# The opening of the first attention: three loads taken in another place of the DMA queue, and the output products in another order

## The edit

In the projection's queue, the load of the sample's query and key columns is issued ahead of the store of chunk 24, and TensorE turns its first two rows after the second third of chunk 25, no longer after the first. Ahead of the last chunk's store the queue now issues the keys of block 2 and the values of block 1. The sample's value columns and the first sample's cached values are loaded at steps 1 and 3 instead of -3. Block 2 is split one step later, and the queries of blocks 2 and 3 are loaded one step later each than the rest of their pattern gave, which puts them behind the key stores. The output tiles run in the order 2, 3, 0, 4, 1, 5, 6, 7, with accumulator banks by place in that order, and VectorE adds a tile's square two places later, not one.

```diff
@@ proj_a
                     if not aux_first and n in (25, 26):
-                        sample_rows_pe(eng, NT * (n - 25) + t)
+                        for job in {(25, 0): [], (25, 1): [0, 1]}.get((n, t), [NT * (n - 25) + t]):
+                            sample_rows_pe(eng, job)
@@ proj_a_sp
+                if n == 24:
+                    sample_cols_sp(sp)
+                if n == A_CHUNKS - 1:
+                    attn_a_loads(sp, 2, "k")
+                    second_values_sp(sp)
                 store_chunk(sp, CH + n, n % 2, scratch[n])
                 if n == 24:
-                    sample_cols_sp(sp)
                     conv_tables_sp(sp)
@@
-        AOUT_ORDER = [2, 3, 0, 1, 4, 5, 6, 7]
+        AOUT_ORDER = [2, 3, 0, 4, 1, 5, 6, 7]
@@ aout_pe
-                mm = aout_part_pe(pe, n, acc_set(n), AHEAD_K if n < 4 else 0, 4, n not in (2, 3), True)
+                mm = aout_part_pe(pe, n, acc_set(p), AHEAD_K if n < 4 else 0, 4, n not in (2, 3), True)
@@ aout_dve
-                    v.wait_ge(res_full, (1, 2, 3, None, 4, None, 5)[p])
-                add_to_h(v, n, n % 2)
-                if p:
-                    square_dve(v, 1, p - 1)
+                    v.wait_ge(res_full, (1, 2, 3, 4, None, None, 5)[p])
+                add_to_h(v, n, p % 2)
+                if p >= 2:
+                    square_dve(v, 1, p - 2)
                 if p >= 6:
                     split_lo_dve(v, 1, p - 6)
+            square_dve(v, 1, KC - 2)
@@ split_at
-            return first_a(x) - (7, 7, 8)[x % NG]
+            return first_a(x) - (7 if x == 2 else (7, 7, 8)[x % NG])
@@
+        def second_values_sp(sp):
+            sp.wait_ge(w_used, U_AOUT)
+            sp.wait_ge(stored[0], 16 * 15)
+            sp.dma_start(raw_a(1, "v"), rows_in_scratch(2, 1)).then_inc(DA.v_in[1], 16)
@@ attn_a_sp
-                for x in range(1, A_GRP):
-                    if k == (first_a(x - 1) + 1 if x > 1 else -3):
-                        if x > 1:
-                            wait_job(sp, ("v", x - 1, 1))
-                        else:
-                            sp.wait_ge(w_used, U_AOUT)
+                for x in range(2, A_GRP):
+                    if k == first_a(x - 1) + 1:
+                        wait_job(sp, ("v", x - 1, 1))
                         sp.dma_start(raw_a(x, "v"), rows_in_scratch(2, x)).then_inc(DA.v_in[1], 16)
...
-                if k == -3:
+                if k == 1:
                     for n in range(2):
                         sp.wait_ge(stored[n], 16 * A_CHUNKS // 2)
                     sp.dma_start(s_vcols, scratch[24:A_CHUNKS, :, SEQ:T].rearrange("c p t -> p c t")).then_inc(ZA.cols, 16)
                 for n in range(NS):
-                    if k == (6 + 3 * n if n else -3):
+                    if k == (6 + 3 * n if n else 3):
                         sample_values_sp(sp, n)
...
                 for x in splitting(k + 2):
-                    if x > 1:
+                    if x > 2:
                         attn_a_loads(sp, x, "k")
-                for x in splitting(k + 1):
-                    if x > 1:
+                for x in range(2, A_GRP):
+                    if k == split_at(x) - (0 if x < 4 else 1):
                         attn_a_loads(sp, x, "q")
```

## The program it belongs to

```
qkv = rms_norm(h) @ w_in               # 36 chunks of 128 columns: 12 q, 12 k, 12 v
for g, (window, dil) in enumerate(((128, 1), (512, 4), (2048, 16))):   # 8 heads of 64 in each group
    q, k = rope(rms_norm(q)), rope(rms_norm(k))
    o[g], lse[g] = causal attention of the prompt within window, every dil-th key
    the sample tokens attend to cached keys and values instead
o = sum over g of o[g] * softmax(lse)[g]
h = h + o @ w_out                      # 8 output tiles of 128 columns
...                                    # rms_norm, ConvFFN, then layer 1
```

## Baseline

| | |
|---|---|
| median of three runs | 2800.3 us (2798.81 to 2800.91) |
| profiled execution | 2800.26 us, span 2798.5 us |
| TensorE (PE) busy | 2671.3 us, 95% |
| VectorE (DVE) busy | 1777.8 us, 64% |
| ScalarE (ACT) busy | 985.8 us, 35% |
| chain that ended last | PE 83%, DVE 7%, issue 5%, ACT 3%, DMA 1% |
| mean granted TensorE clock | 0.967 of full speed |

### One profiled run, no edit

One profiled execution on the slowest core, in us unless ns is written; L12 is line 12 of the kernel. 1 busy time (PEld: TensorE's weight loads), 2 busy tenths in 40 slices (PEclk: granted clock), 3 DMA queues, 4 the chain that ended last, 5 costly groups with the idle time before them and its releaser, 6 DMA issues.

```text
span 2798.5 us, 45971 instructions
## 1 busy us (share of the span) xinstructions
PE 2671.3 (95%) x17542; PEld 2614.9 (93%) x17542; DVE 1777.8 (64%) x2807; ACT 985.8 (35%) x1868; POOL 720.5 (26%) x348
## 2 busy tenths in 40 slices
PE   7999999799999999999999979798999999999998
PEld 6999989799889999999999969798999999999998
DVE  6778736355656666666666868892356666666665
ACT  5666632466523111111111346781221112221112
POOL 2111112234322222222222252461222222222220
PEclk9999999887899999999999989898999999999999
DMA  3222257455343443444344113443533343344442
GB/s 118 85 82 75 76 153 241 143 152 154 100 105 77 88 87 89 84 92 84 93 80 88 47 39 91 151 159 107 122 88 87 87 87 87 87 87 87 87 88 71
DMA packets 226898, 279.91 MB, mean 100 GB/s; under 512 B 29922, under 2 KB 198250, under 8 KB 224706
## 3 DMA queue, kind: packets, MB, share of 16 engines
q1 hardware_dynamic: 226786, 278.41, 39.3%
HBM read 242.10 MB, written 125.67 MB: 131 GB/s over the span
## 4 chain that ended last, share of the span: by engine, by line
PE 83%; DVE 7%; issue 5%; ACT 3%; DMA 1%; SPq 0%; POOL 0%; DVEq 0%; ACTq 0%
PE acc L370 23%; PE acc L372 22%; PE acc L371 22%; PE aux L2026 2%; PE aux L2519 2%; PE acc L1950 2%; PE acc L1993 1%; PE aux L857 1%; PE aux L856 1%; PE acc L2506 1%; DVE arena L1444 1%; PE acc L2489 1%; DVE arena L1463 1%; DVE f_lo L1465 1%; PE acc L1984 1%
## 5 line engine op out<-in xcount | busy, mean ns | idle before, releaser
L370 PE MATMUL acc<-xh,w_hi 128*128 128x344 f32 x3504 | 1132.4, 323 | 23.8 <-DVE xl L756 7.1
L372 PE MATMUL acc<-xh,w_lo 128*128 128x344 f32 x3504 | 1124.7, 321 | 0.0
L371 PE MATMUL acc<-xl,w_hi 128*128 128x344 f32 x3504 | 1124.7, 321 | 0.0
L345 POOL TENSOR_TENSOR w_lo<-w_raw,w_hi 128x1024 fp32r<-128x1024 f32 x190 | 492.2, 2596 | 1745.3 <-ACT w_hi L335 1745.2
L370 PEld LDWEIGHTS acc<-xh,w_hi 128*128 128x128 f32 x3504 | 663.7, 189 | 29.7 <-issue 13.9
L372 PEld LDWEIGHTS acc<-xh,w_lo 128*128 128x128 f32 x3504 | 663.5, 189 | 0.0
L371 PEld LDWEIGHTS acc<-xl,w_hi 128*128 128x128 f32 x3504 | 663.3, 189 | 0.2
L1110 DVE TENSOR_TENSOR hT<-hT,acc 128x1032 f32<-128x1032 f32 x192 | 235.9, 1230 | 409.1 <-PE acc L372 405.2
L335 ACT CAST w_hi<-w_raw 128x1024 fp32r<-128x1024 f32 x190 | 197.6, 1050 | 559.3 <-PE acc L372 517.1
L370 PE MATMUL acc<-f_hi,w_hi 128*128 128x344 f32 x1056 | 341.1, 323 | 19.9 <-DVE f_lo L1465 15.6
L372 PE MATMUL acc<-f_hi,w_lo 128*128 128x344 f32 x1056 | 338.7, 321 | 0.0
(11 more groups left out here) (335 smaller groups left out, 3136.7 us busy)
## 6 DMA issues: line engine op xcount, KB each, us to landing
out_a_w_sample<-in_cache_a_kv_w SPq DMA_DIRECT2D x23, 2848.0 KB
w_raw<-in_ffn_w_up SPq DMA_DIRECT2D x88, 512.0 KB, 3.8
scratch<-arena SPq DMA_DIRECT2D x46, 516.0 KB, 3.1
w_raw<-in_ffn_w_down SPq DMA_DIRECT2D x44, 512.0 KB, 3.6
w_raw<-in_a_w_in SPq DMA_DIRECT2D x36, 512.0 KB, 4.3
out_a_w_sample<-in_cache_a_kv_w SPq DMA_DIRECT2D x8, 2044.0 KB
w_hi<-scratch SPq DMA_DIRECT2D x17, 512.0 KB, 4.0
w_lo<-scratch SPq DMA_DIRECT2D x16, 512.0 KB, 5.8
```

Of the source, the lines that this page charges most:

```text
L345: pool.tensor_tensor(w_lo[:, slot, :], w_raw[:, slot, :], w_hi[:, slot, :].bitcast(F32), ALU.subtract).then_inc(lo_ready, 1)
L370: pe.matmul(out, whi, ahi, start=first, stop=False)
L371: pe.matmul(out, whi, alo, start=False, stop=False)
L372: return pe.matmul(out, wlo, ahi, start=False, stop=last)
```

## Timing with the edit

New time over old: 0.9926, so faster.

The changed kernel takes 2779.82 us in the median of three runs (2778.31 to 2782.22), against 2800.3 us before: a ratio of 0.9926, 95% interval 0.9911 to 0.994. The forecast was 2785 us with a range of 2777 to 2794, faster.

What follows compares the result with a forecast made beforehand. TensorE was taken to set the time nearly everywhere, so the change is worth the idle time it removes there. The terms 4.6 + 9.3 + 2 - 1 made about 15 us: 2785 us, range 2777 to 2794.

Steps and rivals of the forecast that it cites:

- The sample columns: TensorE's 6.64 us idle for the sample columns: rows wanted about 3.8 us later, about 2 us left, 4.6 us gone.
- 2 us of clock: Matmuls after the idle stretches run at a granted clock near half (0.54); fewer gaps give 2 us back.
- The opening: Attention's opening: early block 2 keys, key stores ahead of queries; of 13.3 us idle about 4 stay, 9.3 us saved.
- the 6.91 us wait: Opening: TensorE idles until 526.6 us for block 2's keys, issued at 519.39; issuing at about 513.5 should remove most.
- the 3.35 us behind it: Opening: TensorE's wait on ScalarE, held up behind block 2's late keys; most should go with earlier keys.
- the 3.03 us: Opening: TensorE's wait on a key store's buffer, the store issued behind queries; most should go with stores first.
- The forecast loss in the output tiles: Output tiles: the 3.42 us wait returns before tile 5; one square more behind the last addition loses 1 us.
- The way to a slower time: Loads crowd, blocks 2 and 3's late queries hold ScalarE, output wait grows about 5 us: 2806 us; slower: 0.04.

## Looking back

### Why the prediction was right, and where its terms were off

The change makes the kernel 20.5 us faster (2800.3 to 2779.82 us; ratio 0.9926, 0.9911 to 0.994). The forecast was about 15 us faster, 2785 us, and its range held the time. The cause is that TensorE, which sets the time, stopped waiting at two places: for the sample columns (6.85 us) and in the opening of the first attention (12.34 us). The larger of the two is mainly the order of one DMA queue: with only the queries of blocks 2 and 3 put back ahead of the key stores, 11.14 of the 12.34 us were lost and the kernel took 2790.54 us.

**The sample columns: forecast 4.6 us, measured 6.85.** The forecast said that their load would go out no earlier, that about 2 us of the 6.64 us wait would stay, and that the later use does the work. The load did go out at the same time (378.42 us, before 378.71) and the wait fell by 5.23 us, to 1.41. Most of the rest is what follows a gap. The 6 us behind the long wait ran at a mean granted clock of 0.75 (0.50, 0.76 and 1.00 in its three thirds), those behind the short one at 1.00, with 42 matmuls instead of 33; nine matmuls at the full pace of these rows are about 1.3 us, an estimate. The forecast counted 2 us of clock for all idle stretches together. The Trainium skill's page "TensorE: Matmul & The Clock Gate" (What's actually happening) says that the clock has two levels, 1.2 and 2.4 GHz, chosen by how busy the engine has lately been; the trace agrees, since the clock was at the lower level (0.50) behind 6.64 us of idling and at the full one behind 1.41. With this part alone on the kernel before, the run took 2792.87 us beside 2799.66, so it is kept to the end. How large the part is, is known to about a microsecond: the first scores start at 506.33 to 507.84 us in the six traces that have it, at 513.18 and 514.02 in the two without.

**The opening: forecast 9.3 us of idle time and most of 2 us of clock, measured 12.34.** Between the first scores and the first turn of sample values, TensorE idled 3.90 us instead of 14.68; that is 10.78 us, and 1.56 more came from the clock. The sum was near. What was off is the weight given to its parts, so that the sum came out near is in part luck. The forecast put first that block 2's keys are issued ahead of the last chunk's store. To their lateness it laid the 6.91 us wait and, through ScalarE, the 3.35 us behind it; to the order of queries and key stores it laid only the 3.03 us.

The runs turn this round. With the keys put back behind the store the opening took 27.29 us instead of 27.01. With only the queries of blocks 2 and 3 put back ahead of the key stores it took 38.15, although the keys were early and the sample's loads late. With that order and the later split of block 2 alone on the kernel before, the opening fell from 39.35 to 30.51 us, though the keys' wait stayed at 6.84; the 3.35 us wait went with it, because ScalarE's copy, for which TensorE waits there, no longer stood behind the cast of block 2's queries.

So the order with the later split is worth 8.8 us by itself; how much of that is the split's was not run. In the changed kernel, where the split stays, the order is worth 11.1 us. The other two parts give 1.2 us without it and 3.5 with it. The sample's loads seem the larger of these two: put back to the front they cost 3.9 us of opening, by sending the first key store out later and landing it later, but this and the keys' 0.28 us rest on one trace each, and the two kernels' times (2784.92 and 2784.3 us) do not tell them apart.

The mechanism is a chain through four engines. The queue that starts all transfers works in program order. A load of block 3's queries waits there until GpSimd has split block 2's queries, since both use one buffer. In the kernel before that split ended at 535.50 us, and the load went out at 535.52:

```profile
532.64 2.86 POOL L2285 TENSOR_TENSOR xl<-w_lo,xh 128x1024 fp32r<-128x1024 f32 x1 [1.04 <-ACT xh L2277]
```

Two stores of transposed keys stood behind the load and went out at 535.89. Until such a store lands, VectorE can't refill the staging buffer (it waited 7.56 us, in the changed kernel 2.05); until it does, TensorE's bank stays full. With only block 3's queries moved ahead in the changed kernel, the two stores went out 8.90 us later, TensorE's wait on the staging buffer was 8.29 us, the opening was 8.85 us longer, and the kernel took 2788.4 us.

Why early keys alone bring so little is shown by the same queue: its next loads and stores for the attention stood behind a wait for the last chunk's store to land. With two loads of 512 KB ahead of it that store landed late, and the first key store went out 7.69 us after the first scores; with the loads behind it, 4.52. So the early keys took their own wait from 1.28 us to 0.30, and the two waits behind it grew from 0.38 and 0.55 us to 0.86 and 1.37.

The Trainium skill's page "DMA: Bandwidth & Descriptors" (Issuing engines are not separate DMA queues) says that starting transfers from several engines only saves the issuing time, which is usually small beside the transfer. Here the price of one queue was not issuing time (0.33 us for a query load) but the wait that a load carries for those behind it, 8.90 us. No run issued the stores from another engine.

**The forecast loss in the output tiles: 1 us, measured 1.09.** The forecast said that the 3.42 us wait of TensorE would return before tile 5, because VectorE waits for a square by ScalarE that stands behind a weight cast, and that cast needs tile 1 finished, which now comes later. It returned with 3.42 us. The timeline of ScalarE shows the cast and its wait, before

```profile
808.15 1.04 ACT L335 CAST w_hi<-w_raw 128x1024 fp32r<-128x1024 f32 x1 [13.65 <-PE acc L372]
```

and after

```profile
793.05 1.04 ACT L335 CAST w_hi<-w_raw 128x1024 fp32r<-128x1024 f32 x1 [19.38 <-PE acc L372]
```

so covering tile 0's addition with tile 4 only moved the same wait. The extra square behind the last addition shows as well: the first ConvFFN products now wait a second time, 0.58 us, for their low parts.

```profile
821.16 0.66 PE L370 MATMUL acc<-xh,w_hi 128*128 128x344 f32 x1 [0.58 <-DVE xl L414]
```

The new tile order was not run by itself, but the stage took 70.41 to 70.52 us in the five traces that have it and 68.20 to 69.39 in the three that don't.

**Not forecast: 2.4 us.** The rest of the attention was 1.56 us shorter and everything behind the norm's sums 0.84. Neither is shown to be the change's doing: in the eight traced kernels, whose programs are the same there, the rest of the attention took 222.56 to 227.36 us and everything behind the norm's sums 1948.22 to 1951.55.

**The way to a slower time** was that loads crowd together, that late queries hold ScalarE as long as the keys had, and that the output wait grows. The loads did crowd: the last chunk's store took 6.7 us to land instead of 2.6. But ScalarE waited 1.98 us for block 2's queries where the keys had cost it 7.04, TensorE's longest wait left in the opening is the 1.37 us for block 3's keys, and the output wait stayed at 3.42 us.

### What to carry to other kernels

In a queue that starts transfers in program order, a load is priced by the wait in front of it, paid by everything behind it: put stores that free a buffer ahead of loads that wait for another engine, even if the loads are wanted too. Here one such load, put ahead of two stores, cost 8.85 us. A long wait that the profile pins on a late load can hide this, since the queue's own order makes the next waits: undo each move of a bundle by itself before crediting the one with the longest wait. Moving a product to cover an addition gains nothing where the wait's end hangs on another product's finish; follow the releaser back one engine further.

### What the runs showed of the hardware

One store of 516 KB took 2.6 us to land in the kernel before and 6.7 in the changed one, where two loads of 512 KB had been issued 0.85 and 0.43 us ahead of it (DMA issues in the opening, median us to landing in the last column). Before:

```profile
scratch<-arena SPq DMA_DIRECT2D x1, 516.0 KB, 2.6
```

After:

```profile
scratch<-arena SPq DMA_DIRECT2D x1, 516.0 KB, 6.7
```

With the two loads put behind the store in the changed kernel it took 2.6 us again, so they are the cause: over all eight traces it took 2.6 to 2.7 us in the four without these loads ahead of it and 6.4 to 6.7 in the four with them. The forecast's sum had no term for these 4.1 us, and they took back nearly all that the earlier keys gave.
